# Three products of rounded parts for the output projection and the second layer's projections, and an output norm by tiles

## What was changed

The output norm is done by tiles as the scan finishes them, the third modulation block of a step goes into the scan (one ends behind it), and the scan's last state update, which nothing reads, is left out. The output projection and all projections of the second layer's attention input become three products of rounded parts: ScalarE rounds weights and activations to their hi part, VectorE subtracts for the weights' rest, GpSimd for the activations' rest.

```diff
-            b = MOD_SCAN + 2 * i
-            STEP += [(i, 0), (i, 1), ("mA", b), (i, 2), ("mB", b), ("mA", b + 1), (i, 3), ("mB", b + 1), (i, 4)]
-        OMOD = [("mA", MOD_END), ("mA", MOD_END + 1)]
-        for b in range(MOD_END, MODS - MOD_FIRST):
-            OMOD += [("mB", b)] + [("mA", b + 2)] * (b + 2 < MODS - MOD_FIRST)
+            b = MOD_SCAN + 3 * i
+            STEP += [(i, 0), (i, 1)] + [("mB", b - 1)] * (i > 0) + [("mA", b), (i, 2), ("mB", b), ("mA", b + 1), (i, 3)]
+            STEP += [("mB", b + 1)] + [(i, 4)] * (i < NT - 1) + [("mA", b + 2)]
+        EO = [("on", 0), ("on", 1), "mB", 0, 1, ("on", 2)] + list(range(2, KD))
+        NORMED = [(0, 2), (3,), (1, 4)]
+        NORM_AT = {t: 4 * i for i, t in enumerate(t for tiles in NORMED for t in tiles)}
         SCAN = [(0, 0), (1, 4), (2, 3), (3, 2), (4, 1)]
...
                     act.wait_ge(hs_ready, 8 * n + k + 1)
-                    if n == 1:
+                    if n in (1, 2):
                         for a, b, c in SEGS:
-                            nc.scalar.activation(fh[0][:, k, a:b], hT[:, k, a:b], ACT.Identity,
+                            nc.scalar.activation((fh[0], oi_hi)[n - 1][:, k, a:b], hT[:, k, a:b], ACT.Identity,
...
-                b = MOD_SCAN + 2 * i
+                b = MOD_SCAN + 3 * i
+                if i:
+                    pe_mod_b("scan", step("mA", b - 1), step("mB", b - 1), b - 1)
                 pe_mod_a("scan", step("mA", b), b)
                 nc.tensor.wait_ge(r_ready, i + 1)
...
                 last.then_inc(ps_full[s], 1)
                 pe_mod_b("scan", step("mA", b + 1), step("mB", b + 1), b + 1)
-                nc.tensor.wait_ge(vd_ready, i + 1)
-                s = take("scan", step(i, 4))
-                for j in range(2 * H):
-                    r = slice(j * P, (j + 1) * P)
-                    last = mm(ps[:, s, r], tok[:, tiles[j // H], (j % H) * P:(j % H + 1) * P], sD[:, r], True, True)
-                last.then_inc(ps_full[s], 1)
+                if i < NT - 1:
+                    nc.tensor.wait_ge(vd_ready, i + 1)
+                    s = take("scan", step(i, 4))
+                    for j in range(2 * H):
+                        r = slice(j * P, (j + 1) * P)
+                        last = mm(ps[:, s, r], tok[:, tiles[j // H], (j % H) * P:(j % H + 1) * P], sD[:, r], True, True)
+                    last.then_inc(ps_full[s], 1)
+                pe_mod_a("scan", step("mA", b + 2), b + 2)
+            pe_heads(0)
+            pe_heads(1)
+            b = MODS - MOD_FIRST - 1
+            done(nc.tensor, "scan", step("mA", b))
...
+                if i < NT - 1:
+                    s = full(dve, "scan", step(i, 4))
+                    nc.vector.tensor_tensor(S, S, ps[:, s, :], ALU.add).then_inc(ps_free[s], 1)
+                    done(dve, "scan", step(i, 4))
+            dve_head_squares(st, 1, 5, 3).then_inc(os_ready, 1)
+            dve.wait_ge(state_out, 16)
+            full(dve, "eo", EO.index("mB"))
+            dve_heads(dve, 0)
+            dve.wait_ge(od_ready, 2)
+            for t in NORMED[2]:
+                last = head_scale(nc.vector, t)
+            last.then_inc(on_ready, 1)
+            dve_heads(dve, 1)
+            dve_eo_wlo(dve, 0)
+            dve_heads(dve, 2)
...
+        def dve_head_squares(st, first, end, stride):
+            src = oS[:, first:end or 1, :] if stride == 1 else oS[:, first:end:stride, :]
+            n = 2 if end else 1
+            sq = tmp[:, 4096:4096 + n * 512]
+            st.then(nc.vector.tensor_tensor(sq.rearrange("p (t c) -> p t c", t=n), src, src, ALU.mult))
+            return nc.vector.tensor_reduce(osd[:, NORM_AT[first]:NORM_AT[first] + n * H],
+                                           sq.rearrange("p (i c) -> p i c", c=P), AX.X, ALU.add)
+        def act_head_scale(act, part):
+            a = slice(12 * part, 12 + 8 * part)
+            act.wait_ge(os_ready, part + 1)
+            astep.then(nc.scalar.activation(osd[:, a], osd[:, a], ACT.Ln, bias=eps, scale=1.0 / P))
+            nc.scalar.activation(osd[:, a], osd[:, a], ACT.Exp, scale=-0.5).then_inc(od_ready, 1)
...
+        def pool_heads(pool):
+            pool.wait_ge(od_ready, 1)
+            for t in NORMED[0] + NORMED[1]:
+                head_scale(nc.gpsimd, t).then_inc(on_pool_ready, 1)
+        def pe_heads(part):
+            if part < 2:
+                nc.tensor.wait_ge(on_pool_ready, 2 + part)
+            else:
+                nc.tensor.wait_ge(on_ready, 1)
+            s = take("eo", EO.index(("on", part)))
+            for m, t in enumerate(NORMED[part]):
+                for h in range(H):
+                    last = nc.tensor.transpose(ps[:, s, m * 512 + h * P:m * 512 + (h + 1) * P],
+                                               oS[:, t, h * P:(h + 1) * P], ident)
+            last.then_inc(ps_full[s], 1)
...
+        def act_eo_hi(act, k):
+            nc.scalar.activation(eo_hi[:, k, :], hT[:, k, :], ACT.Copy).then_inc(eo_hi_ready, 1)
+        def act_eo_heads(act, part):
+            done(act, "eo", EO.index(("on", part)))
+            for t in NORMED[part]:
+                a = slice(t * P, (t + 1) * P)
+                nc.scalar.activation(eo_hi[:, 0:H, a], hT[:, 0:H, a], ACT.Copy).then_inc(eo_hi_ready, 1)
+        def pool_eo_lo(pool):
+            full(pool, "scan", step(NT - 2, 4))
+            pool.wait_ge(r_ready, NT)
+            for k in range(H, KD):
+                pool.wait_ge(eo_hi_ready, k - H + 1)
+                nc.gpsimd.tensor_tensor(eo_lo[:, k, :], hT[:, k, :], eo_hi[:, k, :].bitcast(F32), ALU.subtract
+                                        ).then_inc(eo_lo_ready, 1)
+            for n, t in enumerate(t for tiles in NORMED for t in tiles):
+                pool.wait_ge(eo_hi_ready, H + n + 1)
+                a = slice(t * P, (t + 1) * P)
+                nc.gpsimd.tensor_tensor(eo_lo[:, 0:H, a], hT[:, 0:H, a], eo_hi[:, 0:H, a].bitcast(F32), ALU.subtract
+                                        ).then_inc(eo_lo_ready, 1)
...
+        def dve_eo_wlo(dve, n):
+            dve.wait_ge(eo_whi_ready, n + 1)
+            s = wuse("eo", n)[0]
+            nc.vector.tensor_tensor(wring_x[:, s, :], wring[:, s, :], eo_w[n % 3].bitcast(F32), ALU.subtract
+                                    ).then_inc(eo_wlo_ready, 1)
...
+        def pe_eo_part(s, c, w, h, ks, first=False, stop=False):
+            for k in ks:
+                for half in range(2):
+                    last = mm(pair(s)[:, half, :], w[:, k * 256 + c % 2 * P:k * 256 + (c % 2 + 1) * P],
+                              h[:, k, half * HT:(half + 1) * HT], first and k == ks[0], stop and k == ks[-1])
+            return last
+        def pe_eo():
+            early, late = range(H, KD), range(H)
+            rest = wring_x[:, wuse("eo", 0)[0], :]
+            slots = []
+            nc.tensor.wait_ge(eo_whi_ready, 1)
+            nc.tensor.wait_ge(eo_hi_ready, H)
+            for c in range(2):
+                slots.append(take("eo", EO.index(c)))
+                pe_eo_part(slots[c], c, eo_w[0], eo_hi, early, first=True)
+                nc.tensor.wait_ge(eo_lo_ready, H)
+                pe_eo_part(slots[c], c, eo_w[0], eo_lo, early)
+            pe_heads(2)
+            nc.tensor.wait_ge(eo_wlo_ready, 1)
+            for c in range(2):
+                pe_eo_part(slots[c], c, rest, eo_hi, early)
+            nc.tensor.wait_ge(eo_hi_ready, H + NT)
+            for c in range(2):
+                pe_eo_part(slots[c], c, eo_w[0], eo_hi, late)
+                pe_eo_part(slots[c], c, rest, eo_hi, late)
+            nc.tensor.wait_ge(eo_lo_ready, H + NT)
+            for c in range(2):
+                filled(pe_eo_part(slots[c], c, eo_w[0], eo_lo, late, stop=True), "eo", EO.index(c))
+            for c in range(2, KD):
+                n = c // 2
+                nc.tensor.wait_ge(eo_whi_ready, n + 1)
+                s = take("eo", EO.index(c))
+                pe_eo_part(s, c, eo_w[n % 3], eo_hi, range(KD), first=True)
+                pe_eo_part(s, c, eo_w[n % 3], eo_lo, range(KD))
+                nc.tensor.wait_ge(eo_wlo_ready, n + 1)
+                filled(pe_eo_part(s, c, wring_x[:, wuse("eo", n)[0], :], eo_hi, range(KD), stop=True), "eo", EO.index(c))
...
+            slots = []
+            nc.tensor.wait_ge(oi_whi_ready, 2)
+            for k in range(KD + 2):
+                for h, kk, ready in ((oi_hi, k, (h_ready, 16 + k + 1)), (oi_lo, k - 2, (oi_lo_ready, k - 1))):
+                    if not 0 <= kk < KD:
+                        continue
+                    nc.tensor.wait_ge(*ready)
+                    for c in range(4):
+                        if k == 0:
+                            slots.append(take("oi", c))
+                        pe_oi(slots[c], c, oi_w[c // 2], h, [kk], first=k == 0)
+            nc.tensor.wait_ge(oi_wlo_ready, 2)
+            for c in range(4):
```

(188 more changed lines are left out.)

113 lines of the change are left out of this document (60 added, 53 removed).

## The program it belongs to

```python
def delta_diff_output(o_a, z, o_b, onorm, subln, lam_init, w_out):
    ya = (rmsnorm(o_a.transpose(0, 2, 1, 3), onorm) * silu(z)).reshape(B, L, 512)
    yb = (rmsnorm(o_b, subln) * (1.0 - lam_init)).transpose(0, 2, 1, 3).reshape(B, L, 512)
    return concatenate([ya, yb], axis=-1) @ w_out          # 1024 x 1024

def mla_project(h, w_in, q_norm, kv_norm, w_uq, cos, sin):
    cq, ckv, kr = split_cols(h @ w_in, (384, 256, 64))
    q = (rmsnorm(cq, q_norm) @ w_uq).reshape(B, L, 8, 128 + 64)
    ckv = rmsnorm(ckv, kv_norm)
    ...                                                    # rotary on q's last 64 and on kr

def mla_keys_values(ckv, kr, w_ukv):                       # ckv: the tokens and 128 of cache
    kv = (ckv @ w_ukv).reshape(B, L, 8, 128 + 128)
    ...
```

## Baseline

| | |
|---|---|
| median of 3 runs | 2452.94 us (2452.2 to 2458.84) |
| the profiled execution's own time, its span | 2456.16 us, 2454.3 us |
| TensorE busy (matmul, weight load) | 2193.8 us (89%), 1948.5 us (79%) |
| VectorE, ScalarE, GpSimd busy | 1076.1 us (44%), 849.7 us (35%), 488.7 us (20%) |
| mean granted TensorE clock | 0.942 |

### One profiled run, no edit

One profiled execution on the slowest core, in us unless ns is written; L12 is line 12 of the kernel. 1 busy time (PEld: TensorE's weight loads), 2 busy tenths in 40 slices (PEclk: granted clock), 3 DMA queues, 4 the chain that ended last, 5 costly groups with the idle time before them and its releaser, 6 DMA issues.

```text
span 2454.3 us, 35066 instructions
## 1 busy us (share of the span) xinstructions
PE 2193.8 (89%) x14162; PEld 1948.5 (79%) x14163; DVE 1076.1 (44%) x1582; ACT 849.7 (35%) x1228; POOL 488.7 (20%) x283
## 2 busy tenths in 40 slices
PE   5999977848898999989989998968999999999983
PEld 3896756538767999989966588968899898998883
DVE  3521285635723222232221566352463744647774
ACT  4321254212114112231122144133463645546662
POOL 1100003552003000020000100033342433424541
PEclk9999998669999999999999999969999999999996
DMA  7126002821421212111211110026584876748885
GB/s 300 53 95 257 28 34 73 327 73 51 166 95 64 72 69 87 58 36 71 93 48 50 43 35 36 1 88 242 218 321 154 318 268 234 303 169 324 333 329 188
DMA packets 70838, 356.17 MB, mean 145 GB/s; under 512 B 12368, under 2 KB 18128, under 8 KB 38064
## 3 DMA queue, kind: packets, MB, share of 16 engines
q1 hardware_dynamic: 65200, 337.28, 36.9%
q0 software_dynamic: 5504, 16.88, 2.0%
HBM read 319.37 MB, written 34.77 MB: 144 GB/s over the span
## 4 chain that ended last, share of the span: by engine, by line
PE 50%; issue 22%; POOL 12%; DVE 9%; ACT 4%; DMA 2%; POOLq 0%; SPq 0%; DVEq 0%; ACTq 0%
PE ps L587 48%; POOL wring_x L2087 8%; DVE att L1033 2%; ACT tmp L1070 1%; POOL tmp L1246 1%; DVE tmp L1534 1%; POOL tmp L1248 1%; DVE tmp L1043 1%; ACT arena L1070 1%; POOL arena_x L1738 1%; DVE tmp L1474 1%; PE ps L730 1%; DMA xT<-in_x 1%; PE ps L1014 0%; DMA tmp<-tri_blocks 0%
## 5 line engine op out<-in xcount | busy, mean ns | idle before, releaser
L2087 POOL TENSOR_TENSOR wring_x<-wring,arena_x 128x2048 fp32r<-128x2048 f32 (+1 forms) x60 | 284.4, 4747 | 433.2 <-ACT arena_x L2081 433.2
L587 PE MATMUL ps<-arena_x,hT_x 128*128 128x256 f32 (+1 forms) x2536 | 347.4, 289 | 8.6 <-issue 7.6
L587 PE MATMUL ps<-arena_x 128*128 128x320 f32 (+2 forms) x1626 | 327.9, 345 | 24.3 <-DVE arena_x L2061 16.0
L587 PEld LDWEIGHTS ps<-arena_x,hT_x 128*128 128x128 f32 x2536 | 321.7, 194 | 11.7 <-issue 9.0
L2081 ACT ACTIVATE arena_x<-wring 128x2048 fp32r<-128x2048 f32 x153 | 284.1, 1857 | 100.4 <-DMA wring<-in_w_mgu 100.4
L587 PEld LDWEIGHTS ps<-arena_x 128*128 128x128 f32 x1626 | 267.3, 190 | 51.8 <-issue 19.0
L2087 DVE TENSOR_TENSOR wring_x<-wring,arena_x 128x2048 fp32r<-128x2048 f32 (+1 forms) x90 | 215.3, 2401 | 70.1 <-ACT arena_x L2081 70.1
L587 PE MATMUL ps<-hT,wring 128*128 128x320 f32 x832 | 232.3, 442 | 9.2 <-ACT hT L718 6.9
L587 PEld LDWEIGHTS ps<-hT,wring 128*128 128x128 f32 x832 | 161.5, 195 | 79.8 <-issue 15.2
L587 PE MATMUL ps<-tmp_x,arena_x 128*128 128x320 f32 x1024 | 165.0, 313 | 8.0 <-ACT hT L718 8.0
L587 PEld LDWEIGHTS ps<-tmp_x,arena_x 128*128 128x128 f32 x1024 | 156.0, 191 | 8.6 <-issue 8.4
(11 more groups left out here) (328 smaller groups left out, 3004.3 us busy)
## 6 DMA issues: line engine op xcount, KB each, us to landing
wring<-in_w_mgu SPq DMA_DIRECT2D x105, 1024.0 KB, 6.7
wring<-in_w_mod SPq DMA_DIRECT2D x48, 1024.0 KB, 7.5
wring<-in_w_mdn SPq DMA_DIRECT2D x30, 1024.0 KB, 5.6
wring<-in_w_gu SPq DMA_DIRECT2D x22, 1024.0 KB, 4.8
wring<-in_w_mdn SPq DMA_DIRECT2D x20, 768.0 KB, 4.5
wring<-in_w_ev SPq DMA_DIRECT2D x14, 1024.0 KB, 5.3
rows<-arena SPq DMA_DIRECT2D x1, 12288.0 KB, 37.1
wring<-in_w_dn SPq DMA_DIRECT2D x16, 704.0 KB, 4.1
```

What stands on the lines that cost most here:

```text
L587: return nc.tensor.matmul(out, lhsT, rhs, start=first, stop=last)
L2087: eng.tensor_tensor(wslot_x[s][:, 0:size], wslot[s][:, 0:size], whi[b % 6][:, 0:size].bitcast(F32), ALU.subtract).then_inc(ready, 1)
```

## Forecast, written ahead of the run

TensorE was taken to end the chain of waits in the changed stages; -9 - 13 - 5 - 11 = -38 us, with 2 us taken off for small waits, gave 2417 us (2402 to 2434).

## On the chip

New time over old: 0.9868, so faster.

The kernel after the change takes 2423.7 us (2423.64 to 2427.3, 3 runs), 29.2 us less than before; the ratio is 0.9868 with a 95% interval of 0.9835 to 0.9902. The profiled execution's span is 2421.9 us. TensorE is busy for 2159.1 us, VectorE 1102.0, ScalarE 885.9 and GpSimd 538.2 us, so TensorE's matmuls lost busy time and the three others gained some.

A forecast was written before the change was run, and what follows sets the result against it.

The forecast's parts named there:

- the first that was named: Stages where TensorE ends the chain of waits: three products of rounded parts cost 0.483 us, one plain product 0.558 us.
- the other cause named: Between the scan's last step and the output projection: 13.6 us should go almost whole, counted as -13 us.
- Output projection, forecast -9 us by products: Output projection: 128 plain products become 384 rounded ones at 0.161 us, so 70.85 us falls to 61.9 us.
- The 13.6 us ahead of the output projection, forecast -13 us: Blocks move into scan gaps, last state update disappears, half the input channels are multiplied during the heads' norm: -13 us.
- -22 us was forecast: Scan's end through output projection: -9 us by products and -13 us from the stretch ahead of them.
- First projection, forecast -7 us and +2 us of wait: Second layer's first projection: 53.62 to 46.4 us (-7.2), against about 2 us until the first low part stands ready.
- Up projections, forecast -13 us and +2 us of wait: Second layer's up projections: 85.45 to about 72 us (-13), against 2 us of unhidden splits for the normed latents.
- The strongest way to the other side, GpSimd pacing TensorE: GpSimd's low parts, 3.68 us each, 17 of them (63 us), pace TensorE: about 2465 us; chance of slower 0.05.
- 16 were forecast: Second layer's side: -5 us for the first projection and -11 us for the up projections, waits for splits included.

## Afterwards

### Why the prediction was right, and which of its terms were not

The kernel became 29.2 us faster, from 2452.94 to 2423.7 us, where 2417 us was forecast in a range of 2402 to 2434 us. The main cause is the first that was named: TensorE sets the end in these stages, and three products of rounded parts cost it less than one plain product (0.437 us against 0.540 us). With six of the output projection's eight chunks put back to plain products, the stretch from the scan to the output projection's end grew by 10.0 us; with the second layer put back to plain products, its stretch grew by 10.8 us. Scaled to eight chunks that is an estimated 24 of the 30.1 us that the two stretches lost. The rest, some 6 us of the first stretch, is put to the other cause named, work that left the path ahead of the output projection; its shares are not shown: the norm by tiles and the dropped state update were not undone, and with five modulation blocks put back behind the scan the first stretch grew by 14.1 us, but with a wait of TensorE for ScalarE of 7.4 us and a granted clock of 0.50 behind it, which the kernel before did not have.

**Output projection, forecast -9 us by products: too small.** The forecast took 0.161 us for a rounded product, the busy time of a group over its count. But matmuls overlap (309 ns each, a new one every 147 ns), and where groups take turns the overlap counts in both: three such groups were busy for 327.7 us in 306.5 us of the feed-forward. In the last 44.6 us of the output projection after the change, at a granted clock of 1.00, 306 matmuls took 0.146 us each. A plain product put back there took 0.540 us, so three rounded ones (0.437 us) save 0.10 us, not 0.075 us. By the 10.0 us measured for six chunks, eight are worth an estimated 13 us.

**The 13.6 us ahead of the output projection, forecast -13 us: too large.** The modulation blocks and norm evictions there were to go almost whole. The whole stretch lost 20.5 us, so an estimated 7 us are left for this step (20.5 - 13). Part of the reason is shown: VectorE's last additions and squares in the scan ran beside GpSimd's new subtractions, and without four of those the stretch was 2.5 us shorter. Also, the first product of the scan's last step came 57.2 us after its first, against 55.8 us before and 55.7 us with five blocks put back, so the third block of a step costs 1.4 us. And between 667 and 729 us TensorE still stood 2.2 us for the heads' norm and 1.0 us for the first weights' rest, both on VectorE. The two errors of the first stretch cancelled by luck: -22 us was forecast and -20.5 us measured.

**First projection, forecast -7 us and +2 us of wait: the wait was mis-sized.** The stage went from 53.6 to 51.2 us and the way to it from 13.6 to 15.2 us, 0.8 us less instead of 5. GpSimd's first low part stood for 10.19 us while VectorE ran the norm and then two weight rests without a gap, each with two operands in SBUF, and TensorE had run out of hi parts: it stood 4.47 us, and in the next 4.6 us its granted clock was 0.52. When VectorE was made to take the rests after the low parts, that subtraction took 5.82 us, the granted clock behind it was 1.00, and the second layer's stretch lost 5.7 us.

The Trainium skill says the same of that subtraction's wait (SBUF — State Buffer, section "Who interferes with whom": a VectorE instruction with two SBUF inputs contends with a GpSimd instruction that reads SBUF, and the port pair that they share is an exclusive lock). The traces agree, in both directions: GpSimd's 10.19 us became 5.82 us when VectorE's rests moved, and VectorE's 2.48 us became 1.24 us when GpSimd's subtractions were left out. They show one thing more: GpSimd got no turn between VectorE's instructions back to back. Its subtraction began 3.1 us into them and ended 1.40 us after the last, and the low parts that followed in the run with the rests moved took 1.53 us each, so nearly all of it was done after VectorE's last.

The trace before the change held a better price than 2 us: the feed-forward's first low part stands in its chain of waits with 5.81 us:

```profile
763.25 5.81 POOL hT_x L1779
```

**Up projections, forecast -13 us and +2 us of wait: the stage came out right, the wait was too small.** The stage went from 85.5 to 72.9 us, and two errors met in that: a rounded product was priced too high, and the values' products were counted as 60 where the trace shows 72 (six token tiles, two halves, two chunks, three products). By 0.146 us for 320 columns the 384 products and the rotations come to an estimated 69 us; the stage took more, and its first 7.4 us ran at a granted clock of 0.65. Ahead of it the norm of the latents grew by 3.9 us, not 2: besides the rounding of the latents, TensorE took four PSUM buffers at once and stood for the one that the key's rotation still held. Taken one by one, the first up product came 1.8 us sooner, of which 1.0 us was left at the stage's end.

**The strongest way to the other side, GpSimd pacing TensorE, happened in part.** GpSimd's first low part made TensorE stand 4.47 us ahead of the first projection, and four others held the scan's tail for 2.5 us. In the rest of the first projection TensorE's 264 matmuls ran without a wait for GpSimd. The 3.68 us that this rival took for one low part was the mean of two, the first of 5.81 us and one of about 1.5 us, so it was no price for all 17.

So the range held although the terms were off: the second layer's side gave 9.6 us where 16 were forecast, and the first stretch came out by two errors that cancelled.

### What to carry to other kernels

Price a product by a stretch where TensorE runs without a pause, over the matmuls in it, and not by a group's busy time: where groups take turns their overlap counts twice, and here that hid nearly a third of the products' gain (9 of about 13 us were forecast for the output projection). Ahead of a stage that starts with GpSimd's work, look at what VectorE does in those microseconds: work of VectorE that is needed later should be ordered later, which here gave 5.2 to 5.7 us for one wait. A short stand of TensorE can cost more than its length: after 4.5 us of it, the next 264 matmuls took 2.0 us longer, at a low granted clock. And a block of filler work moved into a gap frees its weight slots too, so the next stage's loads start earlier (here by 18.7 us).

### What the runs showed of the hardware

A GpSimd subtraction of 128 x 640 took 10.19 us and 5.82 us for the same data, by nothing but VectorE's order of work, and ended 1.40 and 1.45 us after VectorE's last instruction. In the other direction a VectorE square of 128 x 1024 took 2.48 us beside GpSimd and 1.24 us without it.

A plain float32 product of 128 x 128 by 128 x 320 took 0.540 us back to back, one of rounded parts 0.146 us.

TensorE's granted clock was low behind stands: 0.52 in the 4.6 us after it had stood 4.47 us for GpSimd, where it was 1.00 in the run without that stand (it had been 0.62 and 0.63 over the products just ahead in both), and 0.50 over 10.3 us after it had stood 7.35 us for ScalarE, where it had been 1.00 ahead. That is at or near the lower of its two levels, 1.2 against 2.4 GHz.
